# Two-layer decoder trunk: value projection steps, three loads and one store are placed differently

### What does this kernel compute?

```python
# DEPTH 2, BATCH 8, SEQ 2048, D_MODEL 1024, HEAD_DIM 64, D_FF 2816, TOPK 256
h = x
for i in range(DEPTH):
    h = h + 0.5 * swiglu(rms_norm(h, norm_ffn_a[i]), ffn_a_wg[i], ffn_a_wu[i], ffn_a_wd[i])
    hn = rms_norm(h, norm_mix[i])
    mix = even_mixer(hn, ...) if i == 0 else odd_mixer(hn, ...)
    h = h + mix
    h = h + 0.5 * swiglu(rms_norm(h, norm_ffn_b[i]), ffn_b_wg[i], ffn_b_wu[i], ffn_b_wd[i])
    h = h + sigmoid(rms_norm(h, norm_ple[i]) @ ple_gate[i]) * (p[i] @ ple_proj[i])
return rms_norm(h, final_norm)

def even_mixer(h, ...):          # heads A: top-k sparse attention; heads B: differential attention
    qa, ka, va, qi, ki, wi, qb, kb, vb = split(h @ w_in)
    qa, ka, qi, ki, qb, kb = apply_rope(each)
    out_a = dsa_attention(qa, ka, va, qi, ki, wi, top_k)    # indexer scores, 256 keys per query
    ob = rms_norm(diff_attention(q1, q2, k1, k2, vb, lam), subln) * (1 - lambda_init)
    return concatenate([out_a, ob]) @ w_out

def odd_mixer(h, ...):           # 16 heads, windows 128/1, 512/4 and 2048/16 (width/dilation)
    q, k, v = split(h @ w_in, 3)
    return dilated_mixture(apply_rope(q), apply_rope(k), v) @ w_out
```

### What does the change do?

Four places differ. The values of the last projection are in a new step order: eight half steps of group 0 ahead of the rope items, and the other 24 dealt among them, three for two items, with group 1 of both chunks first; they use banks 6 and 7, the rope items the pairs that begin at 0, 2 and 4. Group 1's weight tile serves both chunks. The 2 MB load of the mixer's rows is in the gate stage ahead, at its step 12. The differential values lie by head in their SBUF tile, and four tokens' blocks of all four heads go out in one store instead of four. The load of the top-k queries of the first half comes after the first values of the projection instead of before its rope tables.

```diff
@@
+def odd_rows_values(h, late, spill):
+    a, b = 2 * h, 2 * h + 1
+    yield ("RT", 1, h)
+    yield ("VM", 1, h)
+    halves = [("VO", h, tb, g, x) for g, c in ((0, a), (1, a), (1, b), (0, b)) for tb in range(4 * c, 4 * c + 4) for x in range(2)]
+    yield from halves[:8]
+    yield from late
+    done, items = 8, 0
+    for n, s in rope_items(1, h):
+        yield s
+        yield from spill.get(n, ())
+        if s[0] == "J" and s[5] == 3:
+            items += 1
+            want = 8 + (len(halves) - 8) * items // 16
+            yield from halves[done:want]
+            done = want
@@ steps()
     yield ("RING", (0, 1, 2, 3))
-    yield ("QL", 0)
     yield from spread(even_proj(1, late_norm(1, 1), joined(quarters(("HL", 0, 0), 9, 18, 27, 36), {40: [("IL", 1)]},
-                                                            quarters(("HL", 1, 0), 45, 54, 63, 72), {58: [("MBL", 0)]})), topk_groups(0), 0.2, 0.96)
+                                                            quarters(("HL", 1, 0), 45, 54, 63, 72), {58: [("MBL", 0)]}), [("QL", 0)]), topk_groups(0), 0.2, 0.96)
@@ steps()
     yield from ple_steps(0, 1, 4, late_norm(3, 1))
-    yield from gate_steps(1, 0, 1, late_norm(4, 1))
+    yield from within(gate_steps(1, 0, 1, late_norm(4, 1)), {12: [("MOL", 0)]})
     yield from down_steps(1, 0, 1, 5)
-    yield from odd_proj(1, late_norm(5, 1), joined(quarters(("HL", 0, 1), 9, 18, 27, 36), quarters(("HL", 1, 1), 45, 54, 58, 63),
-                                                  {3: [("MOL", 0)]}))
+    yield ("RING", (6, 7), None, (0, 2, 4))
+    yield from odd_rows_values(1, late_norm(5, 1), joined(quarters(("HL", 0, 1), 9, 18, 27, 36), quarters(("HL", 1, 1), 45, 54, 58, 63)))
+    yield ALL
@@
+def within(main, at):
+    for n, s in enumerate(main):
+        yield s
+        yield from at.get(n, ())
@@ weight_tiles(), banks of the rope items
-        return [("vo", s[1], s[3], s[4], s[2] // 4)]
+        return [("vo", s[1], s[3], s[4], 0 if s[1] and s[3] else s[2] // 4)]
-                p = A.next("pair", [b for b in A.ring if b % 2 == 0])
+                p = A.next("pair", A.rows)
@@ differential values: tile, eviction, store
-        vbs = tile("vbs", [128, 4, 512], BF16, 174)
+        vbs = tile("vbs", [128, 4, 4, 128], BF16, 174)
-                    fn(vbs[:, tb % 4, :], bank(A.bank[s][0]), AF.Copy).then_inc(sems["vb"], 1)
+                    fn(vbs[:, :, tb % 4, :], bank(A.bank[s][0]).rearrange("p (a n) -> p a n", a=4), AF.Copy).then_inc(sems["vb"], 1)
-                        for hd in range(4):
-                            dma(vbs_d[:, hd, tb - 3:tb + 1, :], vbs[:, :, hd * 128:(hd + 1) * 128], "svb")
+                        dma(vbs_d[:, :, tb - 3:tb + 1, :], vbs[:], "svb")
```

More of the change, by code:

```diff
@@ L519, in __init__ @@
         self.norm = None
+        self.rows = (0, 2, 4, 6)
         self.turn = {}
@@ L645, in count @@
             A.norm = s[2] if len(s) > 2 else None
+            A.rows = s[3] if len(s) > 3 else [b for b in A.ring if b % 2 == 0]
         elif k == "W":
@@ L808, in count @@
                 if s[2] % 4 == 3:
-                    A.up("svb", s, by=64)
+                    A.up("svb", s, by=16)
             else:
```

### What does the profiler show before the change?

How to read it: one execution, slowest core, us unless ns; L and a number is a source line. 1 busy time by engine, 2 the same in 40 slices (tenths; PEclk the granted TensorE clock), 3 DMA queues, 4 the chain that set the end, 5 groups by cost and what they waited for, 6 DMA issues and landing times.

```text
span 3200.6 us, 39782 instructions; the slowest of 8 cores (3183.8 to 3200.6 us)
## 1 busy us (share of the span) xinstructions
PE 2937.4 (92%) x14918; PEld 1277.9 (40%) x15216; DVE 1728.1 (54%) x2683; ACT 1399.4 (44%) x1890; POOL 392.9 (12%) x712
## 2 busy tenths in 40 slices
PE   7998898979899989999888999999996999999997
PEld 2443333433334433433322444434442445544443
DVE  2215898449789988723388414561136424665116
ACT  2111365644466556667566315741110315763114
POOL 0000032111112201200100001210010001210000
PEclk9999999999999999999999999999998999999999
DMA  7458644566434334443544644544488745657443
GB/s 139 76 106 166 142 73 79 114 137 155 106 56 79 65 50 80 102 96 89 127 107 111 127 79 100 113 76 81 88 160 184 154 73 108 151 143 144 74 69 82
DMA packets 173038, 341.02 MB, mean 107 GB/s; under 512 B 63536, under 2 KB 83760, under 8 KB 172848
## 3 DMA queue, kind: packets, MB, share of 16 engines
q0 software_dynamic: 55456, 190.41, 36.1%
q1 hardware_dynamic: 117392, 148.06, 15.7%
HBM read 465.88 MB, written 62.91 MB: 165 GB/s over the span
## 4 chain that ended last, share of the span: by engine, by line
PE 69%; DVE 12%; ACT 7%; DMA 4%; issue 4%; SPq 2%; POOL 0%; DVEq 0%; ACTq 0%; POOLq 0%
PE pp L1218 69%; DVE hn L1632 2%; SPq L1972 2%; DVE t L1629 2%; ACT eX L1472 2%; DVE I L1632 1%; DMA vO<-vs 1%; DVE mk L1637 1%; DMA rope<-rope 1%; DVE stg L1730 1%; DMA qk_s<-stg 1%; ACT eO L1472 1%; DVE act L1629 1%; DVE ptmp L1629 1%; ACT L1472 1%
## 5 line engine op out<-in xcount | busy, mean ns | idle before, releaser
L1218 PE MATMUL pp<-hn,w 128*128 128x512 bf16 x7075 | 1633.2, 383 | 88.6 <-DVE hn L1632 28.7
L1218 PEld LDWEIGHTS pp<-hn,w 128*128 128x128 bf16 x7232 | 694.7, 98 | 972.8 <-issue 85.9
L1218 PE MATMUL pp<-act,w 128*128 128x512 bf16 x2707 | 641.2, 381 | 25.1 <-issue 9.8
L1629 DVE TENSOR_TENSOR act<-sg,pp 128x512 bf16<-128x512 f32 x352 | 240.3, 685 | 638.7 <-PE pp L1218 618.4
L1472 ACT ACTIVATE sg<-pp 128x512 f32<-128x512 f32 x416 | 247.2, 596 | 729.5 <-PE pp L1218 714.3
L1218 PEld LDWEIGHTS pp<-act,w 128*128 128x128 bf16 x2816 | 254.6, 98 | 340.4 <-issue 53.2
L1472 ACT ACTIVATE eX<-pp 128x1024 bf16<-128x1024 f32 (+1 forms) x270 | 254.4, 966 | 185.0 <-PE pp L1218 183.7
L1472 ACT ACTIVATE sq<-h 128x1024 bf16<-128x1024 f32 x144 | 151.5, 1056 | 415.1 <-DVE h L1632 232.0
L1632 DVE SCALAR_TENSOR_TENSOR hn<-h,gsb,rstd 128x512 bf16<-128x512 f32 x256 | 174.7, 747 | 83.2 <-ACT rstd L1472 83.2
L1632 DVE SCALAR_TENSOR_TENSOR h<-pp,h 128x512 f32<-128x512 f32 x128 | 88.2, 690 | 222.6 <-PE pp L1218 221.7
L1632 DVE SCALAR_TENSOR_TENSOR I<-rb,WI,I 128x512 f32<-128x512 f32 (+3 forms) x280 | 187.9, 671 | 21.7 <-ACT rb L1472 14.3
(11 more groups left out here) (115 smaller groups left out, 2282.5 us busy)
## 6 DMA issues: line engine op xcount, KB each, us to landing
w<-ffn_a_wg POOLq DMA_DIRECT2D x44, 512.0 KB, 7.0
w<-ffn_a_wu POOLq DMA_DIRECT2D x44, 512.0 KB, 8.7
w<-ffn_b_wg POOLq DMA_DIRECT2D x44, 512.0 KB, 6.8
w<-ffn_b_wu POOLq DMA_DIRECT2D x44, 512.0 KB, 9.3
w<-ffn_a_wd POOLq DMA_DIRECT2D x32, 512.0 KB, 7.8
hs<-h SPq DMA_DIRECT2D x32, 512.0 KB, 6.5
h<-hs SPq DMA_DIRECT2D x32, 512.0 KB, 8.9
w<-ffn_b_wd POOLq DMA_DIRECT2D x32, 512.0 KB, 7.2
```

The costliest lines, as they stand in the source:

```text
L1218: return pe.op(eng.matmul(out, lhsT=lhsT, rhs=rhs, start=start, stop=stop))
L1629: return dve.op(eng.tensor_tensor(out=out, in0=a, in1=b, op=op))
```

### How fast was the old version?

| | before |
|---|---|
| measured times | 3198.32 us median, 3192.34 and 3223.03 |
| profiled execution, its own time | 3202.18 us |
| span of its slowest core | 3200.6 us (cores: 3183.8 to 3200.6) |
| mean granted TensorE clock, by core | 0.976 to 0.980 of full speed |
| TensorE (PE) busy | 2937.4 us, 92%, 14918 matmuls |
| VectorE (DVE) busy | 1728.1 us, 54% |
| ScalarE (ACT) busy | 1399.4 us, 44% |
| GpSimd (POOL) busy | 392.9 us, 12% |
| chain that ended last | PE 69%, DVE 12%, ACT 7%, DMA 4%, issue 4%, SyncE queue 2% |
| DMA packets | 173038, of which 63536 under 512 bytes |

### What was expected?

VectorE was taken to bound the last projection's rope rows, and the top-k queries to delay the even projection's rope tables. Gains of 19 + 10 + 1 = 30 us took 3198.3 to 3168 us, range 3152 to 3188.

### Did it help?

New time over old: 0.9944, so faster.

Over 13 runs of each kernel the median went from 3201.46 to 3182.23 us. The ratio of after to before is 0.9944, with a 95% interval of 0.9927 to 0.9960: 18 us faster, with 13 to 23 us inside the interval. The forecast was 3168 us against 3198, a gain of 30 us, with a range of 3152 to 3188. The ratios leave out runs in which a die ran at a lower clock.

The account below looks back on a forecast made before the run.

Parts of the forecast that it names:

- What bounds the stage: Last projection: VectorE binds the rope rows, 4.19 us an item against TensorE's 3.5 us, and 64 value matmuls wait behind them.
- 84 us of matmuls: Last projection, values dealt out: 384 matmuls need at least 84 us; with additions 99 us instead of 118, gain 19 us.
- three terms of 5 us: Last projection: about 5 us each added for second-chunk normalization, a late weight tile and the remaining store wait.
- The term for the second chunk's normalization: Last projection: about 5 us added because only 7 us of values now stand ahead of that normalization.
- the term for what remained of the store wait: Last projection: 5 us added for store waiting left after 2 MB are gone and value stores are spread.
- The load of 2 MB: Last projection: one staging store took 21.30 us to land behind eight value stores and this mixer load; removal shrinks the wait.
- it costs nothing in the gates: Gate stage: the mixer load moved there costs nothing, since the gates stream weights with room to spare.
- The rope tables ahead of the queries: Even projection, second half: first multiply moves from 719.12 to about 706; top-k scores may be held a little; gain 10 us.
- The joined value store: Value store by head: one issue with 1 KB pieces instead of four with 256 bytes gives 1 us.
- one term of 10 us: Even projection, second half: gain from rope tables no longer landing behind 1 MB of top-k queries, 30.70 us before.

### Why the prediction held in the last projection and failed in the even one

**The main cause of the gain.** The measured 18 us come from the last projection, where the second half's values are dealt between the rope items. With the dealing alone the kernel took 0.9931 of the time before (0.9902 to 0.9960), and that projection 95.0 us instead of 119.7 as a mean of 8 cores; with the whole change it took 95.9 us.

**What bounds the stage: right.** The prediction said that rope rows are bound by VectorE (4.19 us of multiplies and additions an item, against 3.5 us of matmuls) while 64 value matmuls wait behind them, and that dealt out the stage would be bound by TensorE. After the change VectorE waits 15.8 us for TensorE, and TensorE for VectorE's multiplies not at all, where it had waited 25.0 us; TensorE's idle time in the stage fell from 27 us of 118 to 5 us of 94.

**The size there: 19 us forecast, 24 us measured.** The forecast stage was 84 us of matmuls and three terms of 5 us, 99 us; on the slowest core it measured 94 us. Of the three terms one came out: TensorE waited 4.6 us for two weight tiles (2.8 and 1.8 us), whose loads had been issued only when TensorE had freed their slots. The term for the second chunk's normalization was mis-sized: TensorE stood 0.75 us for it, on every core, although only 8.75 us of value matmuls stood ahead. So was the term for what remained of the store wait: 4.2 us did remain, but on VectorE, which had that time to spare, so TensorE lost none. That is shown by the dealing alone, where 6.5 us of store wait remained on average and the stage was no longer (95.0 us), and where the core with 14.1 us of it had the shortest stage, 92.5 us. The matmuls were put too low: TensorE was busy for 88.7 us, with the few matmuls of the normalization in it and with slower ones at the start of the stage and behind the wait for weights, where the granted clock was 0.93 and 0.90.

**The load of 2 MB: the reason held, the share did not.** The prediction counted its removal as part of why the store wait would shrink. It does that: moved alone, it cut VectorE's wait from 16.1 to 2.5 us and the stage by 14.1 us. But with the values dealt it is worth nothing (95.0 us without the move, 95.9 us with it), because what is left of that wait no longer reaches TensorE. That it costs nothing in the gates held: the time between the two stages is 1530.2 us before and 1530.8 us after.

**The rope tables ahead of the queries: wrong, and this is the step that failed.** The prediction took 10 us for it: "The queries now come later and may hold the first top-k scores a little". The tables did come earlier, the first multiply 18.4 us behind the issue instead of 29.1. But the first score matmul moved from 22.7 to 34.6 us, and the stage took 142.0 us instead of 140.0, so the 10 us were not had; whether it lost anything these means cannot tell, as two executions whose even stage was the same differ by 4.5 us in it. The queries were not held a little, they became the last to land: 10 us were gained on one load and 12 us lost on the other. Both are needed at nearly the same time (on a core that waited long for neither, the first multiply came after 20.0 us and the first score after 22.2 us), and both come out of the same stream: on the slowest core from 684 to 724 us the core's DMA moved 7.14 MB at a mean of 179 GB/s and was full for most of it, of which tables and queries are 2 MB. The Trainium skill, in DMA: Bandwidth & Descriptors, section Issuing engines are not separate DMA queues, says that transfers issued from different engines run on the same 16 DMA engines and interleave. The trace agrees: in that stretch the queue that carries GpSimd's weight tiles, which moved 3.33 MB in it, took 55.2% of the 16 engines' time, and SyncE's queue 36.4%. Issued 1, 12 or 29 us behind the tables, in three kernels, the queries allowed their first score 31.5, 34.6 and 36.9 us behind the tables' issue: the landing moved by 5 us where the issue moved by 28 us. That the other traffic in the stream sets it is the likely reading, not a tested one. So here the order of two loads on one queue moved a wait from one to the other. With the queries issued straight behind the tables the stage took 138.6 us, and on the one core where they landed by 24 us, 130.4 us. That the last of these loads sets the stage is what all traces agree on: on each of the 8 cores in six kernels it ends 98.3 to 101.1 us behind the first multiply of the third rope item, which stands behind both tables and the first scores.

**The joined value store: not settled.** It was put at 1 us. With the queries moved and four stores apart, the even stage took 144.6 us, with the one store 142.0 us. Those 2.6 us are the difference of two kernels that differ elsewhere too, though not in that stage, and less than the 4.5 us mentioned. What is clear is the queue: the queries' load stands behind the store in it and went out 23 to 32 us behind the tables with four stores, 10 to 14 us with one. With the old order of loads no gain of the store has been measured.

**The sum.** Forecast 19 + 10 + 1 = 30 us; measured by stages 24 - 2 = 22 us, and 18 us (13 to 23) by the timed runs. The profiled executions are 24.6 us apart as means of their cores; what goes beyond the 22 us lies in stretches that the change did not touch. The range of 3152 to 3188 us held the 3182 us, and luck had a part in it: one term of 10 us was not had at all, and the last projection gave 5 us more than forecast.

What stays open: why the queries straight behind the tables landed after 22.7 us on one core and after 29.3 to 33.5 us on the other seven. There is a hint: it is the core that issued its tables first in its own span (at 678.6 us, the others at 682.0 to 690.8). In the kernel before and with the dealing alone, too, the two and the three cores that did so first had the queries in 14.6 to 18.1 us, the others in 22.4 to 26.2 us. But in the kernel after no such thing is seen (23.1 and 20.5 us on the first two, 21.1 to 28.1 on the rest), and the spans of the cores are not on one time scale. A load of only the first blocks' queries, which could tell bytes from place in the queue, was not tried.

### What carries over to other kernels?

Where a stage is bound by one engine and work for another waits behind it, deal that work into it evenly; then a wait for stores on the formerly bounding engine costs nothing while it has slack. Two remedies for one wait do not add: ask of each what is left for it once the other is in. When a wait is cured by putting one load ahead of another, find who waits for the other and when; if both are needed at about the same time, the order gains little, and what is left to try is fewer bytes or an earlier issue of both, neither of which was tried here. Before a difference of a few us in one stage is put down to an edit, look how far that stage differs between runs in which it was not edited.

### What did the runs show of the hardware that was not expected?

Issuing a single store can take the queue much longer than its usual half microsecond while the DMA engines are full. In the kernel before, eight value stores of 192 KB kept SyncE's queue from 2368.43 us for 26.52 us, at a DMA share of 1.0, and the staging stores behind them were issued only at 2399.75 us. SyncE's queue (start us, us):

```profile
2368.43 26.52 SPq L1972 DMA_DIRECT2D vs<-vos  x8
2395.14 0.69 SPq L1972 DMA_DIRECT2D MO<-mo_s  x1
2396.02 3.63 SPq L1972 DMA_DIRECT2D h<-hs  x1
2399.75 1.61 SPq L1972 DMA_DIRECT2D qk_s<-stg  x2
```

Such a row holds more than the issuing: from its first start to its last end, the time in which the queue waits for the next tile to be ready included. The chain of waits tells the two apart. The fourth of these stores alone took 15.25 us to issue, while the first three took 0.4 us each:

```profile
2374.40 15.25 SPq L1972
```

In the kernel after, a group of five stores has a row of 17.22 us, but each was issued in 0.36 to 0.71 us, and most of the row is the wait for the fifth tile, whose values come only after the first rope items. So a long row of a queue is first to be taken apart into its instructions.

Full DMA engines moved 198 to 221 GB/s in the stretches with a share of 1.0 or more. And the same load of the same kernel (queries straight behind the tables) landed after 22.7 us on one core and after 29.3 to 33.5 us on the others, with a stage of 130.4 us on that core and 137.0 to 142.5 us on the others. Single cores of one execution served here as comparisons, though not as controlled ones: nobody chose which core had the traffic of which moment.
